# Two decoder layers with grouped MoE: the order of the two items of experts with 65 to 96 tokens

**Profile.** How to read it: one execution, slowest core, us unless ns; L and a number is a source line. 1 busy time by engine, 2 the same in 40 slices (tenths; PEclk the granted TensorE clock), 3 DMA queues, 4 the chain that set the end, 5 groups by cost and what they waited for, 6 DMA issues and landing times.

```text
span 1279.0 us, 17811 instructions
## 1 busy us (share of the span) xinstructions
PE 1088.4 (85%) x6296; PEld 583.8 (46%) x6297; DVE 349.0 (27%) x841; ACT 186.3 (15%) x376; POOL 4.6 (0%) x13
## 2 busy tenths in 40 slices
PE   7999978999976679678899998899999876776685
PEld 5676544444433333334567654445454333333242
DVE  0764551111111111112366454112012111111113
ACT  2233311000010000001323331001001000010000
POOL 0000000000000000000000000000000000000000
PEclk9999989999998889889899999999999988888888
DMA  9914399999999999999951435549999999999995
GB/s 375 397 64 156 127 425 415 422 422 428 427 427 430 427 429 427 429 398 423 419 202 66 163 126 239 221 175 392 428 380 429 428 427 429 427 429 426 429 404 219
DMA packets 37031, 444.63 MB, mean 348 GB/s; under 512 B 4352, under 2 KB 4608, under 8 KB 6144
## 3 DMA queue, kind: packets, MB, share of 16 engines
q1 hardware_dynamic: 35840, 439.91, 82.4%
q0 software_dynamic: 1152, 4.19, 0.8%
HBM read 443.04 MB, written 1.05 MB: 347 GB/s over the span
## 4 chain that ended last, share of the span: by engine, by line
PE 58%; DMA 36%; issue 3%; DVE 2%; DVEq 0%; ACT 0%; SPq 0%
DMA ring<-in_w_down_dram 36%; PE lo L613 12%; PE lo L625 10%; PE acc L524 9%; PE lo L600 5%; PE acc L502 5%; PE lo L725 3%; PE acc L588 3%; PE acc L686 2%; PE lo L588 1%; PE acc L566 1%; PE lo L554 1%; PE lo L543 1%; PE acc L792 1%; PE lo L541 1%
## 5 line engine op out<-in xcount | busy, mean ns | idle before, releaser
L625 PE MATMUL lo<-ring,work 128*32 128x512 f32 x2096 | 262.4, 642 | 135.8 <-DMA ring<-in_w_down_dram 112.6
L625 PEld LDWEIGHTS lo<-ring,work 128*32 128x32 f32 x2096 | 95.7, 115 | 280.5 <-DMA ring<-in_w_down_dram 128.1
L600 PEld LDWEIGHTS lo<-work,h 128*128 128x128 f32 x1152 | 149.8, 207 | 82.0 <-issue 78.3
L613 PE MATMUL lo<-ring,work 128*64 128x512 f32 x800 | 177.4, 599 | 9.5 <-DMA ring<-in_w_down_dram 3.6
L600 PE MATMUL lo<-work,h 128*128 128x128 f32 x1152 | 168.3, 299 | 14.3 <-issue 12.5
L524 PE MATMUL acc<-ring 128*128 128x256 f32 x512 | 119.2, 388 | 0.0
L613 PEld LDWEIGHTS lo<-ring,work 128*64 128x64 f32 x800 | 58.0, 138 | 123.8 <-issue 118.4
L524 PEld LDWEIGHTS acc<-ring 128*128 128x128 f32 x512 | 98.3, 195 | 20.1 <-issue 7.4
L1075 ACT ACTIVATE work<-lo 64x512 f32<-64x512 f32 x24 | 14.3, 594 | 485.8 <-PE lo L625 485.8
L1439 DVE COPY work<-lo 128x512 f32<-128x512 f32 x24 | 16.6, 692 | 213.1 <-PE lo L625 213.1
L1236 DVE COPY work<-lo 128x512 f32<-128x512 f32 x68 | 47.0, 692 | 75.8 <-PE lo L600 75.6
(11 more groups left out here) (195 smaller groups left out, 708.1 us busy)
## 6 DMA issues: line engine op xcount, KB each, us to landing
ring<-in_w_gate_dram SPq DMA_DIRECT2D x64, 2048.0 KB, 17.5
ring<-in_w_up_dram SPq DMA_DIRECT2D x64, 2048.0 KB, 24.7
ring<-in_w_down_dram SPq DMA_DIRECT2D x48, 2048.0 KB, 23.6
ring<-in_w_in_dram SPq DMA_DIRECT2D x24, 1024.0 KB, 26.2
work<-in_w_down_dram SPq DMA_DIRECT2D x16, 1024.0 KB, 25.7
ln_gb<-in_w_down_dram SPq DMA_DIRECT2D x16, 1024.0 KB, 27.6
ring<-in_w_out_dram SPq DMA_DIRECT2D x8, 1024.0 KB, 28.7
ln_gb<-in_ln_dram POOLq DMA_DIRECT2D x8, 512.0 KB, 11.6
```

Source lines behind the costliest of these rows:

```text
L600: mm = nc.tensor.matmul(lo[:, 2 + k // 4, (k % 4) * P:(k % 4 + 1) * P], h[:, t, k * P:(k + 1) * P], place_t[:, t], start=(k % 4 == 0 and t ...
L613: mm = nc.tensor.matmul(lo[half * W:(half + 1) * W, bank, :], lhsT, slot[:, at:at + 512], start=start, stop=stop, skip_group_check=True)
L625: return nc.tensor.matmul(lo[at * T:(at + 1) * T, bank, :], lhsT, slot[:, col:col + 512], start=start, stop=stop, skip_group_check=True)
```

**Timings so far.**

| | before |
|---|---|
| time, median of 3 runs | 1279.87 us (1277.7 to 1282.17) |
| the profiled execution's own time | 1280.67 us |
| its span | 1279.0 us |
| TensorE matmul busy | 1088.4 us (85%) |
| TensorE weight load busy | 583.8 us (46%) |
| VectorE busy | 349.0 us (27%) |
| ScalarE busy | 186.3 us (15%) |
| DMA moved | 444.63 MB, mean 348 GB/s |
| chain that ended last | PE 58%, DMA 36%, issue 3%, DVE 2% |

**Computes.**

```python
def expert_block(args):
    xblk, e = args
    a = jax.nn.silu(xblk @ w_gate[e]) * (xblk @ w_up[e])
    return a @ w_down[e]

yb = lax.map(expert_block, (xb, blk_e)).reshape(rows, D).astype(jnp.float32)
out = jnp.zeros((T + 1, D), jnp.float32).at[row_tok].add(yb * row_gate[:, None])[:T]
```

**Change tried.** Experts with 65 to 96 tokens get a tiny item of their first 32 tokens and then a narrow item of the remaining 33 to 64 (places 32 to 95). The kinds are numbered anew; the instructions of each kind are unchanged, only the tables and the bounds of the branches differ.

```diff
-TINY_KINDS, NARROW_KINDS, FIRST_TINY, KINDS = 3, 5, 2, 7
-FIRST_KIND = (2, 0, 1, 0, 0, 0)
-SECOND_KIND = (0, -2, 2, -1, 2, 3)
+TINY_KINDS, NARROW_KINDS, FIRST_TINY, KINDS = 2, 5, 1, 7
+FIRST_KIND = (3, -3, 4, 0, 0, 0)
+SECOND_KIND = (0, 2, -2, -1, 2, 4)
 SECONDS = (0, 1, -1, 1, 0, 0)
...
-    for kind, place in enumerate((W + p % T, P + p % T, p % T, P + p % W, p % W, p, P + p)):
+    for kind, place in enumerate((P + p % T, p % T, P + p % W, T + p % W, p % W, p, P + p)):
         t[:, C_PLACES + kind * P:C_PLACES + (kind + 1) * P] = place + 1
```

**Predicted.** TensorE was taken as nearly all of the path from 780 to 946 us. Opening stall +4.8, later idle and slow matmuls -2.5 and earlier loads -0.6 summed to +1.7 us: 1281.6 us, range 1276.5 to 1287.5.

**Outcome.** The kernel needs nearly the same time, 0.3% more.

| | before | after |
|---|---|---|
| time, median of 20 runs | 1276.82 us (1273.53 to 1282.87) | 1281.04 us (1277.84 to 1285.09) |
| the profiled execution's own span | 1279.0 us | 1280.7 us |
| TensorE matmul busy | 1088.4 us | 1084.6 us |
| TensorE idle by "issue" before L600 matmuls, 770 to 925 us | 3.2 us, once | 5.8 us, three times |
| chain that ended last | PE 58%, DMA 36%, issue 3% | PE 59%, DMA 35%, issue 4% |

After over before is 1.003, 95% interval 1.0017 to 1.0043: slower by about 4 us. The ratios in this document need not equal the quotient of the two medians to the last digit. The spans of the two profiled executions differ by only 1.7 us: the execution of before that was profiled took 1280.67 us, well above the median of its kernel, and the experiments show part of the reason.

A forecast was written before the change was run, and what follows sets the result against it.

The forecast's parts named there:

- The sign of the sum: Both pairs of layer 1 together: +4.8 - 2.5 - 0.6 = +1.7 us, so a slightly longer time.
- the earlier loads of the second pair give back only 0.61 us: Layer 1, second pair: loads start about 10 us earlier, saving only TensorE's 0.61 us wait before expert 2's down products.
- the opening tiny item adds 3.5 us of idle and 1.3 us of slow matmuls: Layer 1 start, behind gate and up: TensorE waits for code, 4.8 us added, as code arrives sooner than in layer 0.
- the idle of 3.23 us before the last gather belongs to the first tiny item of a layer, and part of it is saved: Layer 1, later tiny item: about 2.5 of 4.8 us (3.23 idle, 3.58 against 2.05 us of matmuls) saved.
- The rival with the larger loss: Layer 1 opening: code no sooner than in layer 0, 6.7 us more, 1286.6 us; chance of slower 0.30.

**Why the prediction's range held and its sum was too small.**

Forecast was 1281.6 us, 1.7 us over the first measured time of before; measured were 1281.04 us and a loss of 0.3% (1.003, interval 1.0017 to 1.0043), about 4 us. The sign of the sum was right; its growth was less than half of the measured one. That the time itself was met within 0.6 us is luck: the forecast started from 1279.87 us, the median of three runs, where the median of twenty was 1276.82, and the 3.05 us too much there offset the 2.5 us of growth that were missing.

**The main cause.** TensorE waits for code in the first pair of layer 1 (the tiny and the narrow item of the first expert that is split in two). The tiny item that now opens the layer stands idle 2.75 us after gate and up and 1.14 us before its last gather, and the narrow item behind it 1.94 us before its last gather. With the order changed for the first expert alone the kernel took 1283.92 us, 1.004 of before (1.0019 to 1.006); changed for the second alone, 1276.8 us, 0.9988 (0.9967 to 1.0009). With the full change and the tiny item's code put in one piece the opening idle fell to 1.38 us and the time to 1275.03 us, 0.9984 of before (0.996 to 1.0008); the old order with that layout took 1282.09 us. In the profile of the full change TensorE has no wait for weights from 770 to 925 us, so the loads of the first pair, which also moved, are not what it waits for. In three profiles of the unchanged kernel three instruction transfers were there exactly where the idle behind the first tiny item was, and absent where it was absent. The Trainium skill ("Runtime: NRT & Kernel Launch", Instruction fetch mechanics) says that instructions come in blocks of 16 KiB, fetched in sequence, and that a taken branch to a block not held has to wait for its transfer; the traces agree, with 0.02 MB to a transfer and idles of up to 7.7 us behind branches. That it is TensorE's own code which those transfers bring is inferred from their times and from the new layout; the traces do not name it.

**Step: the earlier loads of the second pair give back only 0.61 us.** Right. With the order changed for the second expert alone the DMA engines got ahead and stood still before expert 3's down weights came free (DMA share 0.64 there, in place of 0.92 in the first profile of before), and the kernel did not get measurably faster. The wait of 0.61 us before the down products of expert 2 was gone in both kernels where the second pair has the new order; in three profiles of the unchanged kernel it is 0.48 to 0.72 us.

**Step: the opening tiny item adds 3.5 us of idle and 1.3 us of slow matmuls.** Right in kind and near in size: 2.75 us of idle, and 1.23 us more from the gather to the end of the down products (792.53 to 800.44 us, against 816.44 to 823.12 us before). The slow matmuls were put down to missing code; they are slow by the clock, which was granted at 0.50 from 794 to 797 us, behind the idle, and at 1.00 behind the idle of 1.38 us that the new layout leaves. Code did come sooner than in layer 0, where the same jump cost 5.48 us in the same profile: there instruction transfers follow each other about 6 us apart with the DMA engines full, in layer 1 3 to 5 us apart with hardly any other transfer running. No run changed the load of the DMA engines alone.

**Step: the idle of 3.23 us before the last gather belongs to the first tiny item of a layer, and part of it is saved.** This is the step that failed: the prediction took the idle as certain and its saving as 2.5 us. It was read from one execution. In another profile of the same kernel, of a run of 1275.99 us, that idle is absent in layer 1, and of 55 runs of before 35 took under 1279 us. Against an execution that has it, the new order saves 3.23 + 1.53 - 1.14 = 3.6 us there; against one that has not, it adds 1.14 us.

**A term that was missing.** The 1.94 us before the last gather of the narrow item, the second of the pair, were not forecast.

The sum over the two pairs nearly closes. Against the first profile of before: 2.75 + 1.23 - 3.62 - 0.61 + 1.94 = +1.69 us; the stretch from the first gate product of layer 1 to the first of expert 3 grew by 1.59 us (117.55 to 119.14). The spans of these two profiles also differ by 1.7 us, but by chance: the stretch begins 1.90 us later after the change, and what follows it is 1.79 us shorter, and the unchanged kernel varies by as much there. So the forecast of +1.7 met this pair of profiles only because its errors cancel: 0.8 us too much at the opening and 1.1 us too little saved before the last gather, against 1.94 us left out behind the narrow item. Against the profile without the idle the same stretch grew by 5.61 us (113.53 to 119.14). If the 35 of 55 runs under 1279 us are the ones without the idle, and the stretch of the others is the mean of 117.55 and 119.65 us, the mean growth is 0.64 x 5.6 + 0.36 x 0.5 = 3.8 us, an estimate, and the medians differ by 4.2 us. That each run's side of 1279 us tells whether it has the idle fits three profiles and is not shown for the other runs: the start of the stretch (779.78 to 782.47 us) and what follows it (378.98 to 380.99 us) vary between executions too.

**The rival with the larger loss** (code arrives no sooner than in layer 0, 1286.6 us) did not come about: 2.75 us of idle against 5.48.

What stays open is why the unchanged kernel has the idle in some executions only. Its instruction transfers begin alike (790 and 793 us in the run of 1275.99 us, 792 and 796 in that of 1283.01 us); without the idle the fifth and last is over by 804 us, with it four come by 806 us and three more behind 820 us. What tips it was not tried.

**What to carry to other kernels.**

In a loop that branches by kind, the first pass after other code is not priced like the later ones: look at the idle that ends by "issue" behind each branch in the first passes of every stage, and compare the layers. An idle of a few microseconds that stands in one trace may be absent in the next execution of the same kernel, so before a gain or loss of 0.3% is built on it, look at the spread of the runs. Laying the code of the path that comes first in one piece moved more time here (0.9984 against 1.003 of before with the same order of items, about 6 us, of which the profiles show 3 us in the two pairs) than the order of the items did. But it is not free: with the old order the same layout left the kernel at 1.003 of before, as the narrow item that comes first then had its code further off.

**What the runs showed of the hardware that was not expected.**

- The same binary on the same inputs had one idle of 3.23 us, one of 4.25 us and none at the same branch in three profiled executions, with three, three and no instruction transfers beside it. The matmuls behind the idle were slow too: 3.58 and 3.78 us for the sixteen of the gather, against 2.05 us without it, at a granted clock of 0.50 from 829 to 833 us in the run of 1283.01 us against 1.00.
- From 840 to 1262 us, with some fifteen passes through the same branches, none of the four profiles of before and after has an instruction transfer. Not even the only wide item of the program, expert 3 of layer 1 (893 to 902 us), needed one, though its branch had not been taken before; it waited 0.53 us.
- With the tiny code laid ahead of the narrow code, the first narrow product of layer 1 waited 7.72 us and the 64 matmuls took 16.51 us; in the layout of before, where the narrow code comes first, 1.36 us and 13.95 us.
